# Prompt attention of two tiles moved behind the first gathers, the first quarter picked head by head

## The diff under test

- The latent attention of the last two query tiles (16 units, LATE) leaves the attention loop. It becomes a generator `late()` on three engines, taken as background units at ticks 24, 27, ... 81, with copies of its inputs in other places; part 1 follows at ticks that are FRONT = 112 later.
- The first 112 gathers use 11 slots: three of the old ring and eight in space that the merge weights and attention inputs don't hold then. Later gathers use the old 14. The weight loads of part 1 wait until the first 112 gathers have been used, and gather 112 waits for the end of the late attention.
- Quarter 0 is picked head by head as its scores come, and its gathers start after the first head. Quarter 1 is picked between the products of quarter 0.

```diff
-ATT = [("mla", q, h, P * (q + 1)) for q in range(4) for h in range(H)]
+ATT = [("mla", q, h, P * (q + 1)) for q in range(2) for h in range(H)]
 ATT += [("mem", q, h, MEM) for q in range(4) for h in range(XH)]
+AHEAD = len(ATT)
+ATT += [("mla", q, h, P * (q + 1)) for q in range(2, 4) for h in range(H)]
+LATE = len(ATT) - AHEAD
...
+FRONT = 112
+EARLY_SLOTS = (11, 12, 13) + tuple(range(RING, RING + 8))
+SLOT = [EARLY_SLOTS[s % len(EARLY_SLOTS)] if s < FRONT else (s - FRONT + 13) % RING for s in range(len(ORDER))]
...
-    ticks = [4 + 3 * h for h in range(2 * MERGE)]
-    ticks += [152 + 4 * r for r in range(12)]
...
+    ticks = [24 + 3 * k for k in range(LATE + 4)]
+    ticks += [FRONT + 3 * h for h in range(2 * MERGE)]
+    ticks += [FRONT + 148 + 4 * r for r in range(12)]
...
+            sp.wait_ge(u_free, EARLY_U)
+            sp.wait_ge(v_free, EARLY_V)
             for m in range(MPAIRS):
                 load_merge(1, m)
...
+                if s == FRONT:
+                    pool.wait_ge(at_xm, len(GROUPS))
                 if kind == "u":
-                    if e == 0:
+                    if n == 0 and e == 0:
+                        pool.wait_ge(head_id, 1)
+                    elif n == 0 and e == 16:
+                        pool.wait_ge(id_next, 1)
+                    elif e == 0:
                         pool.wait_ge(id_next, n + 1)
...
+            def late():
+
+                for k in range(LATE + 4):
+                    if k < LATE:
+                        u = AHEAD + k
+                        L = ATT[u][3]
+                        dve.wait_ge(at_mm, u + 1)
+                        d = bank[:, 4 + k % 2, L - P:L]
+                        link(tt(d, d, late_mask[:], ALU.add))
+                        link(dve.reduce_max(nmax0[:, u:u + 1], bank[:, 4 + k % 2, 0:L], AX_X))
+                        ts(nmax[:, u:u + 1], nmax0[:, u:u + 1], -MLA_SCALE, None, ALU.mult).then_inc(at_max, 1)
...
+                    yield
...
+            def pick_by_head():
+                for h in range(2):
+                    for a in (2 * h, 2 * h + 1):
+                        dve.wait_ge(sc_ev, a + 1)
+                        top16(val[:, a], vix[:, a], scores[0][:, a])
...
+                    stt(idU[:, 0, 16 * h:16 * h + 16], e1[:, h], float(NKEY), e2[:, h], ALU.mult,
+                        ALU.add).then_inc(id_next if h else head_id, 1)
...
-            bg = Background(part(1))
-            for n in range(2):
-                for piece in pick(n):
-                    pass
+            bg = Background(one_by_one(late(), part(1)))
+            pick_by_head()
             for n in range(QUARTERS):
                 done = n // 4 - 1 if n % 4 == 2 else -1
-                pieces = pick(n + 1) if 1 <= n < QUARTERS - 1 else iter(())
+                pieces = pick(n + 1) if n < QUARTERS - 1 else iter(())
```

More of the change, by code:

```diff
@@ L1 @@
 from contextlib import ExitStack
+from itertools import chain as one_by_one
 import concourse.bass as bass
@@ L103 @@
 PLACE = {entry: s for s, entry in enumerate(ORDER)}
+FRONT = 112
+EARLY_SLOTS = (11, 12, 13) + tuple(range(RING, RING + 8))
+SLOT = [EARLY_SLOTS[s % len(EARLY_SLOTS)] if s < FRONT else (s - FRONT + 13) % RING for s in range(len(ORDER))]
+LAND = [c % RING for c in SLOT]
+USES = [LAND[:s + 1].count(LAND[s]) for s in range(len(ORDER))]
+LAST_USER = [max((r for r in range(s) if LAND[r] == LAND[s]), default=-1) for s in range(len(ORDER))]
+EARLY_U = sum(kind == "u" for kind, _, _ in ORDER[:FRONT])
+EARLY_V = sum(kind == "v" for kind, _, _ in ORDER[:FRONT]) // 4
 PARTS = ((0, 256, (0, 1)), (256, 288, (2, 3, 4)))
@@ L112, in background_ticks @@
 def background_ticks():
-    ticks = [4 + 3 * h for h in range(2 * MERGE)]
-    ticks += [152 + 4 * r for r in range(12)]
-    ticks += [202 + 3 * t for t in range(3)]
-    ticks += [214 + 4 * t for t in range(3)]
-    ticks += [232 + 7 * j for j in range(QJ + 2)]
+    ticks = [24 + 3 * k for k in range(LATE + 4)]
+    ticks += [FRONT + 3 * h for h in range(2 * MERGE)]
+    ticks += [FRONT + 148 + 4 * r for r in range(12)]
+    ticks += [FRONT + 198 + 3 * t for t in range(3)]
+    ticks += [FRONT + 210 + 4 * t for t in range(3)]
+    ticks += [FRONT + 228 + 7 * j for j in range(QJ + 2)]
     return ticks
@@ L185 @@
 GROUPS = att_groups()
+AHEAD_GROUPS = sum(a < AHEAD for _, _, a, _ in GROUPS)
 GROUP_OF = {n: g for g, (_, _, a, b) in enumerate(GROUPS) for n in range(a, b + 1)}
@@ L305, in hybrid_step @@
         smo = at(52, [2, P])
[L307 to L312, removed]
+        kT = at(116.25, [H, SEQ])
+        vtm = at(132.25, [4, 512])
+        mkT = at(140.25, [XH, MEM])
+        prb = at(144.25, [3, 512])
+        prbT = at(150.25, [2, 4, P])
+        otm = at(154.25, [2, 512])
+        late_mask = at(4.75, [P])
+        late_q = at(187, [H, 2 * P])
+        late_prb = at(140.25, [2, 512])
+        late_prbT = at(144.25, [2, 4, P])
+        late_o = at(148.25, [512])
         wmg = at(163, [2, 12, 2 * P])
@@ L318, in hybrid_step @@
         sig = at(114, [2, 288])
-        qp = at(116.25, [2, 288])
+        qp = at(152.25, [2, 288])
         hall_a, hall_b = at(62.5, [2, D]), at(37, [3, D])
@@ L330, in hybrid_step @@
         fold = ident[:, 1, 0:NS]
-        zw = at(119, [2, QW, NS])
-        ring = [at(127 + 4 * i, [D]) for i in range(9)] + [at(187 + 4 * i, [D]) for i in range(RING - 9)]
+        zw = at(154.5, [2, QW, NS])
+        ring = [at(116.25 + 4 * i, [D]) for i in range(9)] + [at(187 + 4 * i, [D]) for i in range(RING - 9)]
+        ring += [at(105, [D]), at(109, [D])] + [at(163 + 4 * i, [D]) for i in range(6)]
         h_dot = bank[:, 2:4].rearrange("p a b -> p (a b)")
@@ L398, in hybrid_step @@
         land0 = [16 * 16 * len(range(i, STEPS, 3)) if i < 3 else 0 for i in range(RING)]
+        late_in = sem("late_in")
+        head_id = sem("head_id")
         (tk_gap, tk_exp, id_next, idvf, idv_done, gelu_done, w_done, wv_done, z_done, u_free, v_free, acc_free) = map(
@@ L567, in _ @@
                 load_merge(0, m)
-            sp.wait_ge(at_mm, len(ATT))
-            sp.wait_ge(at_pv, len(ATT))
-            sp.wait_ge(at_xm, len(GROUPS))
+            sp.wait_ge(at_mm, AHEAD)
+            sp.wait_ge(at_pv, AHEAD)
+            sp.wait_ge(at_xm, AHEAD_GROUPS)
             sp.wait_ge(st_lat, 16 * 4)
@@ L635, in _ @@
                             land[i], 16)
+            pool.wait_ge(qt_ev, 2 * TILES)
+            pool.wait_ge(ms_mm, NB)
+            pool.wait_ge(st_pool, 16 * (NB + 1))
+            pool.tensor_copy(late_q[0:QD], qT[0:QD, :, 2 * P:4 * P]).then_inc(late_in, 1)
             def gather(s, table, ix):
-                pool.indirect_dma_start(out=ring[s % RING], out_offset=None, in_=table[0],
-                                        in_offset=IndirectOffsetOnAxis(ap=ix, axis=0)).then_inc(land[s % RING], 16)
+                pool.indirect_dma_start(out=ring[SLOT[s]], out_offset=None, in_=table[0],
+                                        in_offset=IndirectOffsetOnAxis(ap=ix, axis=0)).then_inc(land[LAND[s]], 16)
             for s, (kind, n, e) in enumerate(ORDER):
@@ L643, in _ @@
                     pool.wait_ge(stored, 16 * 3)
-                if s >= RING:
-                    was, pn, pe = ORDER[s - RING]
+                if LAST_USER[s] >= 0:
+                    was, pn, pe = ORDER[LAST_USER[s]]
                     if was == "u":
@@ L649, in _ @@
                         pool.wait_ge(v_free, v_quads(pn, pe))
+                elif SLOT[s] == RING + 2:
+                    pool.wait_ge(pq_mm, QJ)
+                if s == FRONT:
+                    pool.wait_ge(at_xm, len(GROUPS))
                 if kind == "u":
-                    if e == 0:
+                    if n == 0 and e == 0:
[3 more added lines that the diff above has]
+                    elif e == 0:
                         pool.wait_ge(id_next, n + 1)
@@ L1048, in _ @@
             pe.wait_ge(krk_done, 1)
-            for u in range(len(ATT) + 5):
-                if u < len(ATT):
+            for u in range(AHEAD + 5):
+                if u < AHEAD:
                     att_scores(u)
-                if 2 <= u <= len(ATT) + 1:
+                if 2 <= u <= AHEAD + 1:
                     att_turn(u - 2)
-                if 3 <= u <= len(ATT) + 2:
+                if 3 <= u <= AHEAD + 2:
                     att_values(u - 3)
@@ L1058, in _ @@
                         att_out(g)
-            pe.wait_ge(at_xe, len(GROUPS))
+            pe.wait_ge(at_xe, AHEAD_GROUPS)
+            def late():
+                pe.wait_ge(pq_ev, QJ)
+                pe.wait_ge(sc_ev, QJ)
+                pe.wait_ge(late_in, 1)
+                for k in range(LATE + 4):
+                    if k < LATE:
+                        u = AHEAD + k
+                        _, q, h, L = ATT[u]
+                        if k >= 2:
+                            pe.wait_ge(at_exp, u - 1)
```

(137 more changed lines are left out.)

## The computation

```python
def merge_branches(pool_y, mla_o, mem_o, gates, lp):
    ...
    merged = (g[:, :, 0] * (pool_y @ lp['w_pool_out'])
              + g[:, :, 1] * (mla_o.reshape(B, T, MLA_HEADS * V_HEAD) @ lp['w_mla_out'])
              + g[:, :, 2] * (mem_o @ lp['w_x_out']))
    return merged @ lp['w_o']

def peer_ffn(h, lp):
    ...
    v1, i1 = lax.top_k(s1, PEER_TOPK)
    v2, i2 = lax.top_k(s2, PEER_TOPK)
    cand = (v1[..., :, None] + v2[..., None, :]).reshape(N, PEER_HEADS, PEER_TOPK * PEER_TOPK)
    ...
    sc, sel = lax.top_k(cand, PEER_TOPK)
    idx = jnp.take_along_axis(cidx, sel, axis=-1).reshape(N, PEER_HEADS * PEER_TOPK)
    gate = jax.nn.softmax(sc, axis=-1).reshape(N, PEER_HEADS * PEER_TOPK).astype(h.dtype)
    ...
        a = jax.nn.gelu(jnp.einsum('cd,ckd->ck', hc, peer_u[ic]), approximate=False)
        return jnp.einsum('ck,ckd->cd', gc * a, peer_v[ic])
```

## Where the time went without the edit

| what | value |
|---|---|
| median of 3 runs | 2359.6 us (2356.33 to 2363.61) |
| time of the profiled execution | 2363.25 us |
| its span | 2361.5 us |
| TensorE (PE) busy | 1403.1 us, 59% of the span |
| VectorE (DVE) busy | 1196.7 us, 51% |
| ScalarE (ACT) busy | 403.7 us, 17% |
| GpSimd (POOL) busy | 1110.4 us, 47% |
| moved by the DMA engines | 687.35 MB, of which 579.94 MB by the software queue |

### Its profile

The page is one execution under the profiler, slowest core; times in us unless marked ns, Lnnn a source line. Parts: engine busy times, 40 slices in busy tenths (PEclk is TensorE's granted clock), DMA queues, the critical chain, the costliest instruction groups (busy, mean ns, idle before and its releaser), DMA issues.

```text
span 2361.5 us, 22207 instructions
## 1 busy us (share of the span) xinstructions
PE 1403.1 (59%) x6922; PEld 806.3 (34%) x6922; DVE 1196.7 (51%) x2862; ACT 403.7 (17%) x1227; POOL 1110.4 (47%) x1225
## 2 busy tenths in 40 slices
PE   7997787999887578765766333333333333322348
PEld 5875545788775445442433000000000000000012
DVE  2104324511147976468567566576575575674400
ACT  2213223510112121102212101101101101011000
POOL 0004510000024456556666666666666666666662
PEclk9998897999998789886887655555655565565679
DMA  6214633045359899999999999999999999999995
GB/s 200 72 64 130 166 105 125 1 139 158 125 200 329 316 393 377 390 341 380 399 397 371 366 375 363 366 373 375 365 371 369 367 361 375 379 364 369 369 369 189
DMA packets 269164, 687.35 MB, mean 291 GB/s; under 512 B 36039, under 2 KB 119912, under 8 KB 269039
## 3 DMA queue, kind: packets, MB, share of 16 engines
q0 software_dynamic: 161792, 579.94, 65.3%
q1 hardware_dynamic: 107255, 106.00, 14.1%
HBM read 681.84 MB, written 4.18 MB: 290 GB/s over the span
## 4 chain that ended last, share of the span: by engine, by line
PE 28%; POOL 23%; issue 13%; DMA 13%; DVE 9%; another core or an unknown queue 8%; SPq 4%; ACT 1%; DVEq 1%; ACTq 0%; POOLq 0%
POOL arena L638 23%; PE bank L669 20%; DMA arena<-in_peer_u_dram,arena 7%; DVE arena L1867 5%; PE bank L1147 5%; DMA arena<-in_peer_v_dram,arena 3%; PE bank L665 2%; DVEq L1803 1%; SPq L513 1%; SPq L509 1%; SPq L510 1%; DMA arena<-in_x_sample_dram 1%; DMA arena<-in_w_pool_out_dram 1%; DMA arena<-in_w_mla_out_dram 1%
## 5 line engine op out<-in xcount | busy, mean ns | idle before, releaser
L1147 PE MATMUL bank<-arena 128*32 128x512 f32 x2176 | 480.7, 949 | 788.7 <-DMA arena<-in_peer_v_dram,arena 730.8
L1867 DVE CUSTOM_DVE_ANT_0 arena<-arena,bank 128x1024 f32<-128x1024 f32 x544 | 655.2, 1220 | 413.4 <-DMA arena<-in_peer_u_dram,arena 378.5
L638 POOL DMA_INDIRECT arena<-in_peer_u_dram,arena x544 | 518.2, 952 | 617.6 <-DVE arena L1852 391.1
L669 PE MATMUL bank<-arena 128*128 128x256 f32 (+7 forms) x2940 | 712.9, 400 | 94.4 <-DVE arena L1769 26.8
L638 POOL DMA_INDIRECT arena<-in_peer_v_dram,arena x544 | 521.8, 959 | 372.9 <-remote 156.3
L669 PEld LDWEIGHTS bank<-arena 128*128 128x128 f32 (+2 forms) x2940 | 547.2, 195 | 268.4 <-issue 108.3
L1147 PEld LDWEIGHTS bank<-arena 128*32 128x32 f32 x2176 | 98.0, 147 | 1139.3 <-issue 1138.3
L1178 ACT ACTIVATE arena<-bank 128x256 f32<-128x256 f32 (+12 forms) x321 | 124.6, 418 | 435.7 <-PE bank L669 167.0
L665 PE MATMUL bank<-arena 128*128 128x128 f32 (+4 forms) x766 | 121.7, 307 | 58.1 <-DMA arena<-in_cache_k_rope_dram 16.9
L630 POOL DMA_DIRECT2D arena<-in_cache_kv_latent_dram x64 | 34.6, 541 | 229.4 <-issue 229.4
L1178 ACT ACTIVATE arena<-arena 32x8 f32<-32x8 f32 x544 | 115.8, 213 | 128.6 <-issue 57.2
(11 more groups left out here) (142 smaller groups left out, 853.5 us busy)
## 6 DMA issues: line engine op xcount, KB each, us to landing
arena<-in_w_in_dram SPq DMA_DIRECT2D x30, 1024.0 KB, 5.8
arena<-in_w_peer_q_dram SPq DMA_DIRECT2D x16, 1024.0 KB
arena<-in_peer_u_dram,arena POOLq DMA_INDIRECT x544
arena<-in_peer_v_dram,arena POOLq DMA_INDIRECT x544
arena<-in_cache_kv_latent_dram POOLq DMA_DIRECT2D x64, 128.0 KB
arena<-in_cache_kv_latent_dram SPq DMA_DIRECT2D x64, 128.0 KB, 2.1
arena<-in_w_o_dram SPq DMA_DIRECT2D x8, 1024.0 KB
arena<-in_cache_mem_k_dram SPq DMA_DIRECT2D x8, 512.0 KB, 5.1
```

Of the source, the lines that this page charges most:

```text
L638: pool.indirect_dma_start(out=ring[s % RING], out_offset=None, in_=table[0], in_offset=IndirectOffsetOnAxis(ap=ix, axis=0)).then_inc(land[ ...
L669: last = pe.matmul(dst, lhs(k), rhs(k), start=(k == 0), stop=(k == n - 1))
L1147: last = pe.matmul(bank[rows_out, c], zw[:, n % 2, QW // 4 * j + m], ring[at_slot[j] % RING][:, c * 512:(c + 1) * 512], start=(first and m ...
L1867: dve.tensor_tensor_reduce(ring[s % RING], ring[s % RING], h_dot, 1.0, 0.0, ALU.mult, ALU.add, act_a[:, n % 2, k:k + 1]).then_inc(u_free, 1)
```

## A guess before measuring

VectorE was taken to bound the kernel up to gather 64, DMA transfers from there on. Gather 64 some 50 us earlier, less 26 for deferred weights and 12 for ring and first load, gave 12 us gained: 2348 us, range 2325 to 2370.

## On the chip

The kernel needs nearly the same time, 0.42% more.

| | before | after |
|---|---|---|
| median | 2362.8 us (20 runs) | 2371.8 us (20 runs) |
| ratio | | 1.0042 (1.0032 to 1.0053) |
| span of the profiled execution | 2361.5 us | 2373.8 us |
| DVE busy | 1196.7 us | 1196.2 us |
| POOL busy | 1110.4 us | 1114.6 us |

What follows compares the result with a forecast made beforehand.

Steps and rivals of the forecast that it cites:

- the start of gather 64: Start of gather 64, just before the first V gather at 820.9 us: forecast near 770 us, some 50 us earlier.
- the transfers set the end: From gather 64 on: 561 gathers of 0.52 MB start in 800 us at DMA share 0.98; before that VectorE decides.
- The first product: First product of quarter 0, before at 723.5 us after two whole picks: forecast near 648 us by picking head by head.
- The 97 us: Time between the old first product and gather 64, carried over to the new kernel, with 25 us added.
- The 33 us of the attention move: Sixteen attention units between 414.0 and 447.2 us leave the loop: all that follows them comes 33 us earlier.
- The pick between products: One pick added between the first product and gather 64: about 20 us.
- 8 us on that: V gathers 64 to 111 on the ring of 11, eight slots hanging on one group: 8 us lost.
- cost about 26 us: 9.5 MB, mostly second-part weights, moved before between 689 and 820 us, now wait until gather 112: about 26 us at 370 GB/s.
- The 4 us for the first load: First weight load, which nothing fetches ahead any more: 4 us lost.
- Together 38 us were forecast behind gather 64: Losses behind gather 64: 26 us for waiting weights and 12 us for the short ring and first weight load.
- The forecast's way to the other side: Late units on three engines and the short ring stall gathers some 35 us, not 12: about 2371 us; slower had 0.23.

## Review

### Why the prediction was wrong

The forecast was 2348 us, 12 us gained, with 2325 to 2370 as the range; 2371.8 us was measured, 9 us lost. The main cause of the loss is the pick change: the first quarter picked head by head ahead of the products, the second between them. With the attention move alone the kernel takes 0.9997 of the time before (0.9981 to 1.0013), with the pick change alone 1.0059, with both 1.0042. The pick change starts the gathers earlier, but takes no work off VectorE ahead of the first V gather, and it adds waits there. In the kernel with both, the wait is that of the sixth gather for its slot, below. The attention move doesn't pay for this, since its lead of 41.9 us at the start of gather 64 (gathers are counted from 0) is all given back behind it: 14 us up to gather 112 and 33 us from there on.

The step that failed is the start of gather 64, from which on the forecast had the transfers set the end: "near 648 + 97 + 25 = 770 us, some 50 us earlier". It started at 788.2 us, 31.5 us earlier. The first product came even before its forecast, at 642.4 us. (The 97 us run to the first V gather; to gather 64 they are 96.2, which changes nothing.) But the sum ran on from there as if rows kept landing. After five gathers, GpSimd waited 29.2 us for the last query weights to be read, since the sixth gather's slot lies on them, and VectorE stood for 23.2 us. The condition is in the new kernel's gather loop, and the forecast did not ask for it (QJ is sixteen, the query products of the first two tiles):

```python
                elif SLOT[s] == RING + 2:
                    pool.wait_ge(pq_mm, QJ)
```

With this wait alone taken away (two kernels with 13 early slots, otherwise equal) the stretch from gather 0 to 64 shrank from 160.2 to 143.8 us and the ratio fell from 1.0020 to 0.9949. With 13 slots that turned the sign; with 11 it was not run.

In the profiled executions the last gather came 12.3 us later, where the forecast had the end 12 us earlier. Of these 24 us, 18.5 are the start of gather 64 (31.5 in place of 50) and 6 the stretch behind it (44 lost in place of 38). The other terms, one by one:

- The 33 us of the attention move ahead of the gathers were right: with that move alone the first gather started 35.9 us earlier and gather 64 41.9 us earlier.
- The pick between products was priced at 20 us, as busy time. What it costs is what it waits for: with the pick change alone VectorE stood 19.0 us for an exponential behind late query weights and 15.6 us at a merge unit, and gather 64 came 11 us later than before.
- "8 us on that" for the short ring: gathers 64 to 112 took 12.9 us more than before, and this hides a part, since before the same stretch also fetched weights of the second part. With the twelve merge weight loads of that part cut down in both kernels, it takes 22.2 us more (91.9 against 69.7). Thirteen slots in place of 11 took back 10.6 us. The profile shows two sides of one hole there: TensorE makes its first sum only behind the late units, at 815.2 us, and GpSimd waits 12.5 us for it; the longer ring did not remove that wait (10.1 us with 13 slots), but caught up afterwards. So part of it may belong to the late units.
- "cost about 26 us" for 9.5 MB that now wait until gather 112. The bytes were right: before, six of the twelve loads went out ahead of gather 64. The price was not: cutting all twelve took 30 us off what lies behind gather 64 in the kernel after and 15 us off the kernel before, so the deferral cost about 15 us in the traces. By the times alone it is 6 us, inside their intervals. The 4 us for the first load were not measured by themselves.
- Together 38 us were forecast behind gather 64 and 44 were lost. That this comes near is luck: the bytes were priced too high, and the stalls too low. With the loads cut in both kernels the new one still takes about 29 us longer behind gather 64. The forecast's way to the other side, stalls by the late units and the short ring of some 35 us in place of 12, was thus nearer in size than its sum; that the 2371 us it named were nearly measured is luck in part, since its sum still had gather 64 at 770 us and the bytes at 26 us.

The whole in one line, from the starts of the gathers: 57.0 us earlier at gather 0, less 25.5 up to gather 64, less 12.9 up to 112, less 30.9 up to the last one, is 12.3 us later.

What stays open: how much of the stretch from 64 to 112 is the late units and how much the ring alone (no kernel moved the first sum ahead of the units), and what the 6.5 us are that the kernel after loses behind gather 112 with the loads cut in both.

### What to carry to other kernels

When the first transfer is moved earlier, ask for each of its successors what frees its buffer: one buffer that lies on memory still in use holds back the whole queue behind it, and the engine that feeds on it. Work that is put between the steps of a stream brings its waits with it, in program order; price it with what it waits for, and look at whether the transfers that now start earlier share the DMA engines with the loads that those waits hang on. Loads that filled the gaps of a stretch bound by an engine were partly free, and cost more once they stand where the DMA engines are busy: by the traces 30 us in place of 15 here, which the times alone leave open.

### What the runs showed of the hardware that was not expected

- A DMA share near 1 did not mean that no more could be moved. Late in the kernel after the gathers moved 369 GB/s at share 0.98, weight loads beside them raised it to 396 at 1.04, and U gathers alone with free slots moved 409 at 1.02. Pricing 18.9 MB of added weights by 370 GB/s gives 51 us; cutting them gave 30 us.
- With the gathers running beside them, the eight query weight loads, 1 MB each, were issued over 82.7 us in place of 65.2 (the kernel with the pick change alone). Each of the later loads waits in the program for earlier products, and these wait for their weights; TensorE stood 17.3 us in one piece.
- TensorE's granted clock fell to the lower of its two levels (0.50, that is 1.2 GHz) in the kernel after from 700 to 800 us, where it was busy 35% of the time with attention units spread over the products:

```profile
700.00:800.00 100.00, 35.40 (x108) 23.11 (x109) 93.51 (x234) 22.57 (x69) 42.98 (x46) 0.50 0.69 232
```

By the Trainium skill, page "TensorE: Matmul & The Clock Gate", Part 1, the throttled state is the default and activity releases it; the trace agrees, with 0.50 here and 0.90 between 1050 and 1100 us, where TensorE was busy 81% of the time. What it costs the late units was not measured by itself.
